# Attention scores one slot earlier, convolution units over three pairs of PSUM banks, and two kinds of transposes moved

## The diff under test

1. Score pair r of a step is issued in slot r instead of slot r + 1, and all that follows from it (p times v, the transposes of P, denominators, stores) is one slot earlier. In slot 0 VectorE takes the maximum after its copy of k.
2. Near steps' convolution units use bank pairs 3, 0, 2, 3, 0, 3 instead of 1, 3, 0, 3, 0, 3. The four score pairs stand behind the second (one), the fifth (two) and the last unit (one), instead of two behind the third and two behind the fifth.
3. The transposes of x (`pe_xT`) stand before the slot's projection unit instead of behind it.
4. In the last step the DMA transpose of B of tile u = 1 is issued in slot 4 and that of u = 0 in slot 7, instead of both in slot 7.

```diff
-                ws = (1, 2, 0) if t < NF - 1 else (1, 3, 0, 3, 0, 3)
+                ws = (1, 2, 0) if t < NF - 1 else (3, 0, 2, 3, 0, 3)
...
     def qslot(t, s):
 
-        r = s if t == NS else s - 1
-        return [16 * (t - NF - 1) + r] if att(t) and 0 <= r < (16 if t == NS else 12) else []
+        return [16 * (t - NF - 1) + s] if att(t) and s < (16 if t == NS else 12) else []
...
     def pvslot(t, s):
-        return listed(t, s, 8, {4: 0, 5: 1, 6: 4, 7: 5}, {0: 7, 1: 8, 2: 10, 3: 11},
+        return listed(t, s, 8, {4: 0, 5: 1, 6: 4, 7: 5}, {0: 6, 1: 7, 2: 9, 3: 10},
                       {0: 8, 1: 10, 2: 12, 3: 14, 4: 16, 5: 17, 6: 18, 7: 19})
...
     def ptslot(t, s):
-        return listed(t, s, 8, {6: 1, 7: 2}, {0: 4, 1: 6, 2: 8, 3: 10, 4: 12, 5: 13},
+        return listed(t, s, 8, {6: 1, 7: 2}, {0: 3, 1: 5, 2: 7, 3: 9, 4: 11, 5: 12},
...
-    def sp_Bt(c):
-        for u in (1, 0):
+    def sp_Bt(c, us=(1, 0)):
+        for u in us:
             sp.wait_ge(*freed(c, "c4"))
-            sp.wait_ge(s_st, nst(c))
+            sp.wait_ge(s_st, nst(c - 1, 0) if us == (1,) else nst(c))
...
                 if t == NS:
...
+                    if s == 4:
+                        sp_Bt(NS - 1, (1,))
                     if s == 7:
-                        sp_Bt(NS - 1)
+                        sp_Bt(NS - 1, (0,))
...
         elif w == 1:
             if c + 1 < NS:
                 pe.wait_ge(s_XX, max(0, 2 * c))
+        elif w == 2:
+            if c + 1 < NS:
+                pe.wait_ge(s_Sa, max(0, nst(c - 1) + 2 if c >= 1 else 0))
             if att(c + 1):
-                pe.wait_ge(s_nm, 2 * (16 * (c - NF) + (11 if c + 1 < NS else -1)))
-        elif w == 2:
-            pe.wait_ge(s_Sa, max(0, nst(c - 1) + 2 if c >= 1 else 0))
+                pe.wait_ge(s_nm, 2 * (16 * (c - NF) + (12 if c + 1 < NS else 0)))
...
             for k, b in enumerate(corder(t - 1)):
                 pe_conv(t - 1, b)
-                if k in (2, 4):
-                    for q in qs[k - 2:k]:
-                        pe_qk(q)
+                for q in {1: qs[0:1], 4: qs[1:3], 5: qs[3:4]}.get(k, []):
+                    pe_qk(q)
...
+                for cc, s0 in owned(t):
+                    if s - s0 in (1, 4):
+                        pe_xT(cc, 1 if s - s0 == 1 else 0)
                 if s in pu:
                     pe_unit(t, pu[s])
                 for cc, s0 in owned(t):
-                    if 1 <= s - s0 <= 6:
-                        u = 1 if s - s0 <= 3 else 0
-                        if s - s0 in (1, 4):
-                            pe_xT(cc, u)
-                        else:
-                            pe_st(cc, u, (s - s0 - 2) % 3)
+                    if s - s0 in (2, 3, 5, 6):
+                        pe_st(cc, 1 if s - s0 <= 3 else 0, (s - s0 - 2) % 3)
...
                 for q in qslot(t, s):
-                    dv_max(q)
+                    if s > 0:
+                        dv_max(q)
...
+                if s == 0:
+                    for q in qslot(t, s):
+                        dv_max(q)
```

More of the change, by code:

```diff
@@ L364, in pvslot @@
     def pvslot(t, s):
-        return listed(t, s, 8, {4: 0, 5: 1, 6: 4, 7: 5}, {0: 7, 1: 8, 2: 10, 3: 11},
+        return listed(t, s, 8, {4: 0, 5: 1, 6: 4, 7: 5}, {0: 6, 1: 7, 2: 9, 3: 10},
                       {0: 8, 1: 10, 2: 12, 3: 14, 4: 16, 5: 17, 6: 18, 7: 19})
     def ptslot(t, s):
-        return listed(t, s, 8, {6: 1, 7: 2}, {0: 4, 1: 6, 2: 8, 3: 10, 4: 12, 5: 13},
+        return listed(t, s, 8, {6: 1, 7: 2}, {0: 3, 1: 5, 2: 7, 3: 9, 4: 11, 5: 12},
                       {k: 3 + 2 * k for k in range(8)})
     def oslot(t, s):
-        return listed(t, s, 4, {2: 2, 3: 6}, {0: 9, 1: 12}, {0: 11, 1: 15, 2: 18, 3: 20})
+        return listed(t, s, 4, {2: 2, 3: 6}, {0: 8, 1: 11}, {0: 11, 1: 15, 2: 18, 3: 20})
     def snslot(t, s):
-        return listed(t, s, 4, {3: 0}, {0: 5, 1: 9, 2: 13}, {0: 5, 1: 9, 2: 13, 3: 16})
+        return listed(t, s, 4, {3: 0}, {0: 4, 1: 8, 2: 12}, {0: 5, 1: 9, 2: 13, 3: 16})
     def esslot(t, s):
-        return listed(t, s, 4, {2: 0, 3: 2}, {0: 6, 1: 10}, {0: 6, 1: 10, 2: 14, 3: 17})
+        return listed(t, s, 4, {2: 0, 3: 2}, {0: 5, 1: 9}, {0: 6, 1: 10, 2: 14, 3: 17})
     def dnslot(t, s):
-        return listed(t, s, 4, {2: 1, 3: 3}, {0: 8, 1: 11}, {0: 8, 1: 12, 2: 15, 3: 17})
+        return listed(t, s, 4, {2: 1, 3: 3}, {0: 7, 1: 10}, {0: 8, 1: 12, 2: 15, 3: 17})
     def stslot(t, s):
-        return listed(t, s, 2, {1: 7}, {0: 13}, {0: 16})
+        return listed(t, s, 2, {1: 7}, {0: 12}, {0: 16})
     def pslot(t, s):
@@ L731, in pe_qk @@
             pe.wait_ge(s_Sa, 2 * (NF - 1))
-            pe.wait_ge(s_cf2[2], convs_on(NS - 1, 2))
-        if q % 16 in (0, 12):
+            pe.wait_ge(s_cf2[1], convs_on(NS - 1, 1))
+        if q % 16 in (1, 13):
             m = q // 16 + NF + 1
-            pe.wait_ge(s_cf2[1], convs_on(NS - 1 if m == NS else m - 1 if q % 16 == 12 else m - 2, 1))
+            pe.wait_ge(s_cf2[2], convs_on(NS - 1 if m == NS else m - 1 if q % 16 == 13 else m - 2, 2))
         if j == 0:
```

## The program it belongs to

```python
h = rms_norm(x, norm_in_g)
z, xbc, dt_raw, q, k, v, ga = split(h @ w_in)
xbc = silu(depthwise_conv5(xbc) + conv_b)          # channels xs, Bm, Cm
y = ssd(xs, dt_f, A_f, Bm, Cm) + reversed_ssd(xs, dt_b, A_b, Bm, Cm) + d_skip * xs
# states of a chunk of 128: S <- decay * S + Bm^T (xs * dt * decay)
y_ssd = rms_norm(y * silu(z))
# attention: 128 queries see 384 keys, |i-j| <= 128
logits = q k^T / 8 + bias;  m = max(max(logits), sink);  p = exp(logits - m)
o = p v / (sum(p) + exp(sink - m))
y_attn = rms_norm(o * silu(ga))
out = rms_norm(x + concat(y_ssd, y_attn) @ w_out)
```

## Where the time went without the edit

| | before |
|---|---|
| median of 3 runs | 1697.11 us (1695.36 to 1701.87) |
| profiled execution, slowest core | 1693.4 us, span 1692.3 us |
| TensorE matmul busy | 1472.5 us (87%) |
| VectorE busy | 1220.6 us (72%) |
| ScalarE busy | 1166.9 us (69%) |
| GpSimd busy | 663.7 us (39%) |
| granted TensorE clock, cores | 0.967 to 0.970 of full speed |
| 790 to 830 us, about one near step: TensorE, VectorE, ScalarE busy | 36.22, 32.00, 33.59 us of 40 |
| same stretch: busy share of the DMA engines | 0.94 |

### Its profile

The page is one execution under the profiler, slowest core; times in us unless marked ns, Lnnn a source line. Parts: engine busy times, 40 slices in busy tenths (PEclk is TensorE's granted clock), DMA queues, the critical chain, the costliest instruction groups (busy, mean ns, idle before and its releaser), DMA issues.

```text
span 1692.3 us, 53273 instructions; the slowest of 8 cores (1682.0 to 1692.3 us)
## 1 busy us (share of the span) xinstructions
PE 1472.5 (87%) x15728; PEld 1006.2 (59%) x15728; DVE 1220.6 (72%) x2959; ACT 1166.9 (69%) x2634; POOL 663.7 (39%) x839
## 2 busy tenths in 40 slices
PE   0588888898899999989989966899999999999995
PEld 0477767677777777777777743444444444444442
DVE  2567665448877787877877865787888888888873
ACT  4566666548887888888887763566666766666663
POOL 2001010002222222222222222577777777777774
PEclk9899999999999999999999977999999999999997
DMA  8799996248998899999998789876766766677663
GB/s 231 210 212 261 281 270 173 60 96 163 195 205 183 202 192 196 208 185 204 194 200 172 159 224 215 220 171 162 184 179 189 178 163 179 180 189 176 168 163 93
DMA packets 488916, 316.62 MB, mean 187 GB/s; under 512 B 417696, under 2 KB 424192, under 8 KB 487936
## 3 DMA queue, kind: packets, MB, share of 16 engines
q1 hardware_dynamic: 488640, 313.22, 79.4%
HBM read 139.60 MB, written 72.88 MB: 126 GB/s over the span
## 4 chain that ended last, share of the span: by engine, by line
PE 52%; issue 13%; DVE 11%; ACT 10%; DMA 7%; SPq 4%; POOL 1%; DVEq 1%; ACTq 0%; POOLq 0%
PE PJ L587 16%; PE PJ L1587 10%; PE PJ L1605 6%; PE QP L749 4%; PE QP L1646 3%; SPq L471 3%; DMA xf<-x 3%; DMA pT<-P 3%; DVE Lt L1795 3%; ACT P L933 2%; PE PX L655 2%; PE QP L1633 2%; PE PX L771 2%; DMA stg<-w_in 1%; DVE CBm L1785 1%
## 5 line engine op out<-in xcount | busy, mean ns | idle before, releaser
L587 PE MATMUL PJ<-hT,w_sb 128*128 128x256 bf16 x4128 | 495.9, 275 | 21.8 <-ACT xpad L900 9.8
L587 PEld LDWEIGHTS PJ<-hT,w_sb 128*128 128x128 bf16 x4128 | 399.4, 98 | 87.1 <-issue 30.0
L1183 DVE CUSTOM_DVE_ANT_0 LG<-QP,biasQ_sb,nsk 128x384 f32<-128x384 f32 (+1 forms) x512 | 288.9, 609 | 91.7 <-PE QP L749 76.1
L933 ACT ACTIVATE P<-LG,nm 128x384 bf16<-128x384 f32 (+1 forms) x512 | 306.1, 599 | 68.7 <-DVE nm L1183 48.0
L1605 PE MATMUL PJ<-wo,catT 128*128 128x512 bf16 x1024 | 244.4, 382 | 4.4 <-DMA catT<-catbf 4.4
L1587 PE MATMUL PJ<-wzg,hTc 128*128 128x512 bf16 x1024 | 245.4, 383 | 0.0
L1795 DVE SCALAR_TENSOR_TENSOR Lt<-QP,CBm 128x512 bf16<-128x512 f32 x256 | 175.8, 687 | 60.9 <-ACT QP L1706 51.2
L1605 PEld LDWEIGHTS PJ<-wo,catT 128*128 128x128 bf16 x1024 | 98.8, 98 | 117.2 <-issue 9.1
L1587 PEld LDWEIGHTS PJ<-wzg,hTc 128*128 128x128 bf16 x1024 | 98.1, 98 | 115.1 <-issue 9.8
L1706 ACT ACTIVATE QP<-QP 128x512 f32<-128x512 f32 x256 | 148.8, 582 | 18.9 <-PE QP L1646 18.9
L749 PE MATMUL QP<-KTz,QT 128*128 128x384 bf16 (+2 forms) x672 | 126.2, 297 | 38.1 <-ACT xbcT L920 31.5
(11 more groups left out here) (164 smaller groups left out, 2982.8 us busy)
## 6 DMA issues: line engine op xcount, KB each, us to landing
xf<-x SPq DMA_DIRECT2D x64, 512.0 KB, 5.6
xr<-x SPq DMA_DIRECT2D x32, 512.0 KB, 4.8
out<-fin SPq DMA_DIRECT2D x32, 512.0 KB, 3.3
os<-ob SPq DMA_DIRECT2D x31, 512.0 KB, 3.7
oc<-os SPq DMA_DIRECT2D x31, 512.0 KB, 5.3
stg<-w_in SPq DMA_DIRECT2D x24, 512.0 KB, 6.4
xbcs<-xbcT SPq DMA_DIRECT2D x32, 384.0 KB, 5.9
xbc<-xbcs SPq DMA_DIRECT2D x32, 384.0 KB, 4.2
```

The source lines that it names most:

```text
L587: m = pe.matmul(out[:, c * 256:(c + 1) * 256].rearrange("p (a b) -> p a b", a=2), w_sb[:, kc, col + c * 128:col + (c + 1) * 128], hT[t % 3 ...
L933: ac.activation(P4[g % 3][:, (q % 2) * 2 + par, c0:384], LG[q % 4][:, par, c0:384], AF.Exp, scale=-1.0, bias=nm[m % 2][:, h:h + 1], accum_ ...
L1183: dv.tensor_tensor_reduce(out=LG[q % 4][:, par, c0:384], in0=QK[2 * (q % 2) + par][:, c0:384], in1=biasQ[:, h, c0:384], scale=-1.0, scalar ...
```

## Expected

It took TensorE as running almost without a gap in near steps (40.4 us each). A net loss of 0.4 us a step, 6 us in 15 steps, less 3 us in the last: 1697.1 + 6 - 3 = 1700 us, range 1682 to 1712.

## Timing with the edit

Change in run time: +1.3%.

| | before | after |
|---|---|---|
| median | 1696.84 us (1695.36 to 1701.87, 4 runs) | 1719.41 us (1716.88 to 1720.79, 3 runs) |
| ratio to before, 95% interval | | 1.0132 (1.0112 to 1.0152) |
| span of the profiled execution, slowest core | 1692.3 us | 1718.3 us |
| one near step, core 4 | 40.42 us | 42.34 us |
| granted clock, cores | 0.967 to 0.970 | 0.972 to 0.979 |

What follows compares the result with a forecast made beforehand.

Steps and rivals of the forecast that it cites:

- The transposes: Second transposes wait for VectorE's second state addition; their slot ends 14.6 us after k's start, against 12.6: 2.0 us lost.
- The start of unit k: Near steps, after the convolutions: unit k starts 7.2 us after the last q unit instead of 8.5, 1.3 us gained.
- The scores one slot earlier: On VectorE, one more score eviction of 1.1 us stands between the copy of k and XXd.
- The banks and the order of the units: Among the convolutions: first score stops waiting for a bank (2.10 us before); the fourth unit then waits for the first silu.
- The last step: The 8.70 us wait for Bt nearly vanishes, but transposes of P share its queue: 3 us gained.
- the score pair already done: In each near step, one score pair less is left for later: 0.33 us gained.

## Afterwards

### Why the prediction was wrong

The measured cause of the slowdown is two groups of instructions of TensorE that were put ahead of results they need: the transposes of x for the second of a step's two tiles (u = 0), and the first p times v of a step. With both put back and the rest of the change left in, the kernel took 1698.98 us instead of 1719.41 us, against 1696.33 us before. Each alone brought it to 1708.75 and 1709.04 us.

The prediction had the first of these and not the second. Two steps of its sum failed. It counted 1.3 us a step as gained up to unit k (the first projection unit of a step), and 0.1 us was gained. And it had no term for the wait of the first p times v, which is 0.76 us in one step of the trace and cost 10.4 us in all. The sum came to a loss of 0.4 us a step and to 1700 us, where 1.9 us a step and 1719.41 us were measured.

- **The transposes: right, to 0.1 us in the step.** I counted that the second state addition ends 11.9 us after the start of unit k, and that the slot with the transposes ends 14.6 us after it, against 12.6 before, since the transposes wait for that addition on VectorE and hold the projection unit behind them. The trace of the kernel after has 848.98 - 837.03 = 11.95 us and 851.66 - 837.03 = 14.63 us. Of the 2.0 us between the two kernels, 1.11 are the wait right before the transposes, and 0.8 the longer wait for XXd (the scaled input of the state matmuls) earlier in the step. The move of both tiles' transposes alone, made in the kernel before, took it from 1696.33 to 1716.25 us. The Trainium skill, "PSUM — Partial Sum Buffer", section "Engine vs sequencer instructions", says that matmuls start and complete in program order; the trace agrees: unit x0 needs nothing of the state addition and still starts at 849.57 us, behind the transposes at 849.13 us.
- **The start of unit k: wrong by 1.2 us a step.** I took it to come 7.2 us after the last q unit instead of 8.5. It came 837.03 - 828.65 = 8.38 us after, against 821.96 - 813.51 = 8.45 before, so the 1.3 us gained was 0.1. My sum had only the fourth convolution unit's wait for a silu and one wait for score maxima. It left out that the second unit uses the bank of the last q unit, and waits 0.45 us for ScalarE's copy out of it. The rest must be waits that I took too small: the trace has 0.26 us before the fourth unit and 0.44 us for the maxima before the scores of slot 0. How far each was off isn't known, since the prediction gave them no sizes of their own.
- **The first p times v: missing from the sum.** It moved from slot 7 to slot 6, but the VectorE instruction that frees its PSUM bank (ob, the scaled output of the previous tile's second half) stayed in slot 6, behind the state addition and the small instructions of dt. TensorE waits for it 7.4 us in nine times over ten steps, at most 1.0 us. Putting the p times v back alone saved 10.4 us. This is nearly half of the whole loss, and was to be read from the kernel's tables of slots, in which the entry of this ob did not change.
- **The scores one slot earlier: a cost I had, and one I had not.** One eviction more of about 1.1 us before XXd raised that wait from 0.91 to 1.73 us. But the shift also brings ScalarE into a wait for the DMA transposes of P (10.8 us before, 31.4 us after, over 560 to 980 us), which can delay its copy of unit x4 by enough to stop TensorE. With the slot shift alone the kernel took 1701.53 us, against 1696.25 us.
- **The banks and the order of the units: a gain, as far as it goes.** Alone they gave 1688.16 us against 1696.25 us. The wait of 2.10 us for the first silu became one of 1.51 us. With the slot shift beside them, and both misplaced groups put back, nothing of this gain is left (1698.98 us).
- **The last step: 3 us expected from the earlier Bt, none shown.** The wait for Bt of 8.7 us became two of 3.1 and 2.9 us, but the waits for the transposes of P in the same queue grew from 4.1 to 9.1 us. From the cumulative sums of the step before to the forward pass it took 78.4 us before and 77.0 us after, on the mean of the eight cores, and 75.4 us in the kernel with the slot shift alone and Bt issued as before. No run has the earlier Bt alone. That the full queue hands the gain back is a reading of these waits, not shown by an experiment.

The sum as it should have been, per step: 0.1 gained at unit k, 2.0 lost by the end of the slot with the transposes, 0.8 lost at p times v, 0.33 gained by the score pair already done: 2.4 us lost, against 42.7 - 40.4 = 2.3 us between steps without a disturbance. The mean over 15 steps is 1.9 us, which includes steps in which not every wait appears, and steps of the kernel before that were themselves up to 1.8 us longer.

The parts measured by themselves are 10.7 us (transposes of u = 0), 10.4 us (p times v), 5.3 us (slot shift) and a gain of 8.1 us (banks). That adds up to 18.3 us of the 22.6 us. The transposes of u = 1 and the earlier Bt were never timed by themselves, and where the other 4 us lie is open.

### What to carry to other kernels

Moving an instruction earlier on an engine that works in order helps only if its inputs and its output buffer are ready then; otherwise what stands behind it waits as well, as unit x0 did here. So for each moved instruction, find when its last input ends and when its PSUM bank is freed, on the timeline of the engine that does it, and check that the freeing instruction moved too. When a schedule is shifted by a slot, check every table of slots pair by pair, those that did not change above all.

### What the runs showed that I had not expected

- Taking one wait away lets another show: with the transposes of u = 0 put back in the kernel after, TensorE's waits for ScalarE's copies grew from 1.9 us (core 0) to 4.5 us (core 3) over ten steps, and 10.7 us were gained where the removed wait alone was 11.3 us in ten of 15 steps.
- With the scores and what follows them one slot earlier, ScalarE once stood 4.61 us for a DMA transpose of P, in a step in which the queue took 7.57 us over two such transposes. Two alone took 1.43 and 1.56 us a few microseconds later. So the 7.57 us are probably waiting for the most part, for the last exponentials or for other transfers; neither is shown.
- VectorE has idle time in the step (1.67 us before the copy of k), and is still what TensorE waits for shortly after: its share of busy time, 71%, doesn't show it.
